# Row-tile loads and squares moved on ScalarE, attention weights cast straight into SBUF, w_up cast in the mixer

## The edit

The loads of x and mem for the squares are issued by ScalarE's own queue, each right after the normalisation that read the same buffer. The squares of block `it+1` are taken at the top of iteration `it`, in iteration 0 after the third tanh, instead of block `it+2` near the end of `it`; DVE's root of iteration 0 moves behind the third gate. The load of a block's residual rows moves from the end of one SyncE iteration to the top of the next. The casts of pool_w and w_out start later. The four attention weights are cast from f32 straight into SBUF at the end of the mixer, wk in two halves, with no copy in HBM; the four casts of w_up are issued in iterations 1 to 4. GpSimd's halo comes before its tree.

```diff
--- before.py
+++ after.py
@@ -82,7 +82,6 @@
     dx1 = nc.dram_tensor("x1", [NSEQ, SEQ, D], F32, kind="Internal").ap()
     dx2 = nc.dram_tensor("x2", [NSEQ, SEQ, D], F32, kind="Internal").ap()
     dwub = nc.dram_tensor("wub", [NFF * 128, 2 * D], BF16, kind="Internal").ap()
-    dwb = [nc.dram_tensor("wb%d" % i, [128, KD, D], BF16, kind="Internal").ap() for i in range(4)]
     dout = nc.dram_tensor("out", [NSEQ, SEQ, D], F32, kind="ExternalOutput").ap()
 
     with ExitStack() as st:
@@ -197,11 +196,10 @@
         cst, cwd, cwv, dgx = sig("cst"), sig("cwd"), sig("cwv"), sig("dgx")
         d_vec, d_gain, d_pw, d_gf = sig("d_vec"), sig("d_gain"), sig("d_pw"), sig("d_gf")
         d_win = [sig("d_win%d" % i) for i in range(6)]
-        d_wout, d_wk, d_wqt, d_wv, d_wo, d_wdn = sig("d_wout"), sig("d_wk"), sig("d_wqt"), sig("d_wv"), sig("d_wo"), sig("d_wdn")
+        d_wout, d_wk, d_wqt, d_wv, d_wo, d_wdn = sig("d_wout"), [sig("d_wk0"), sig("d_wk1")], sig("d_wqt"), sig("d_wv"), sig("d_wo"), sig("d_wdn")
         d_gffn, hnf = sig("d_gffn"), sig("hnf")
         d_hT = [sig("d_hT%d" % i) for i in range(4)]
         d_wub = [sig("d_wub%d" % i) for i in range(4)]
-        d_wb = [sig("d_wb%d" % i) for i in range(4)]
         d_xin = [sig("d_xin%d" % i) for i in range(4)]
         d_xr = [sig("d_xr%d" % i) for i in range(4)]
         d_st = [sig("d_st%d" % i) for i in range(4)]
@@ -337,8 +335,9 @@
 
             def keys(b):
                 e.wait_ge(*te.at(("mem", 3)))
-                e.wait_ge(*d_wk.at(0))
                 for c in range(KD):
+                    if c % 4 == 0:
+                        e.wait_ge(*d_wk[c // 4].at(0))
                     bk = bank(("k", c), kted if c % 2 else kte, c)
                     mms(bk[:], [(wk[:, k, c * 128:(c + 1) * 128], memT[:, k, :]) for k in range(KD)]).then_inc(*m_k.ev(c))
                     if c == KD - 2:
@@ -554,34 +553,51 @@
                 e.wait_ge(*fc2.at((b, j, 0)))
                 e.activation(out=aGV[n % NA][:, 0, :], in_=aGV[n % NA][:, 0, :], func=AF.Silu).then_inc(*fsi.ev((b, j)))
 
-            for t in range(8):
-                e.wait_ge(*d_xin[t % 4].at(("mix", t)))
-                square("mix", t, xin[:, t % 4, :])
-                if 1 <= t <= 3:
+            def load_next(b, i):
+
+                if b < NB:
+                    e.wait_ge(*hn.at(("mix", b * 4 - 4 + i)))
+                    e.dma_start(out=xin[:, i, :], in_=mix_rows(dx, b, i)).then_inc(*d_xin[i].ev(("mix", b * 4 + i), 16))
+                elif b == NB:
+                    e.wait_ge(*hn.at(("mix", NB * 4 - 4 + i)))
+                    e.dma_start(out=xin[:, i, :], in_=dmem[i // 2, (i % 2) * 128:(i % 2) * 128 + 128, :]).then_inc(*d_xin[i].ev(("mem", i), 16))
+
+            def squares(b):
+                for i in range(4):
+                    t = b * 4 + i if b < NB else i
+                    ph = "mix" if b < NB else "mem"
+                    e.wait_ge(*d_xin[i].at((ph, t)))
+                    square(ph, t, xin[:, i, :])
+
+            for i in range(4):
+                e.dma_start(out=xin[:, i, :], in_=mix_rows(dx, 0, i)).then_inc(*d_xin[i].ev(("mix", i), 16))
+            for t in range(4):
+                e.wait_ge(*d_xin[t].at(("mix", t)))
+                square("mix", t, xin[:, t, :])
+                if t:
                     normed("mix", t - 1, xin[:, t - 1, :])
-                if t == 3:
-                    normed("mix", 3, xin[:, 3, :])
+                    load_next(1, t - 1)
+            normed("mix", 3, xin[:, 3, :])
+            load_next(1, 3)
             e.wait_ge(*d_gain.at(0))
             e.wait_ge(*d_vec.at(0))
             for it in range(NB):
+                if it:
+                    squares(it + 1)
                 for c in range(4):
                     tanh(it, c)
                     if it >= 2 and c in (1, 2):
                         silu(it - 2, c - 1)
+                    if it == 0 and c == 2:
+                        squares(1)
                 for g in range(4):
                     if it + 1 < NB:
                         normed("mix", (it + 1) * 4 + g, xin[:, g, :])
+                        load_next(it + 2, g)
                     upool(it, g)
                 if it >= 1:
                     conv_sq(it - 1, 0)
                     conv_sq(it - 1, 1)
-                for i in range(4):
-                    if it + 2 < NB:
-                        e.wait_ge(*d_xin[i].at(("mix", (it + 2) * 4 + i)))
-                        square("mix", (it + 2) * 4 + i, xin[:, i, :])
-                    elif it + 2 == NB:
-                        e.wait_ge(*d_xin[i].at(("mem", i)))
-                        square("mem", i, xin[:, i, :])
                 if it >= 1:
                     pscale(it - 1)
             for i in range(4):
@@ -822,7 +838,7 @@
                     if it == 0:
                         table(8 + 2 * c)
                         table(9 + 2 * c)
-                    if c == 1:
+                    if c == (1 if it else 2):
                         if it + 1 < NB:
                             root("mix", (it + 1) * 4, 4)
                         else:
@@ -1037,8 +1053,6 @@
                 load_win(i)
             e.wait_ge(*cst.at("mask"))
             e.wait_ge(*rv.at(("mix", 3)))
-            e.dma_start(out=poolw[:], in_=dpoolw).then_inc(*d_pw.ev(0, 16))
-            e.dma_start(out=w_out[:], in_=dw_out).then_inc(*d_wout.ev(0, 16))
             e.wait_ge(*d_vec.at(0))
             for ct in range(8):
                 e.tensor_tensor(out=convw[:, ct], in0=mask.unsqueeze(1).to_broadcast([128, NJ * 4, 32]),
@@ -1055,20 +1069,24 @@
             e.wait_ge(*cst.at(("head", 3)))
             e.wait_ge(*cwv.at("all"))
             e.wait_ge(*cwd.at("all"))
+            e.dma_start(out=poolw[:], in_=dpoolw).then_inc(*d_pw.ev(0, 16))
+            e.wait_ge(*m_val.at((0, 3)))
+            e.dma_start(out=w_out[:], in_=dw_out).then_inc(*d_wout.ev(0, 16))
             for it in range(NB):
+                if it == NB - 1:
+                    e.wait_ge(*m_pool.at((NB - 1, 3)))
+                    for i in range(2):
+                        e.dma_start(out=wk[:, :, i * 512:(i + 1) * 512], in_=dw_k[:, :, i * 512:(i + 1) * 512]).then_inc(*d_wk[i].ev(0, 16))
+                    e.dma_start(out=wqt[:], in_=dw_qt).then_inc(*d_wqt.ev(0, 16))
+                halo(it)
                 tree(it)
-                halo(it)
                 if 1 <= it <= 4:
-                    src = (dw_k, dw_qt, dw_v, dw_o)[it - 1]
-                    e.dma_start(out=dwb[it - 1], in_=src).then_inc(*d_wb[it - 1].ev(0, 16))
-                elif it in (5, 6):
-                    cast_wup(it - 5)
+                    cast_wup(it - 1)
+            e.wait_ge(*m_conv.at((NB - 1, 3)))
+            e.dma_start(out=wv[:], in_=dw_v).then_inc(*d_wv.ev(0, 16))
+            e.dma_start(out=wo[:], in_=dw_o).then_inc(*d_wo.ev(0, 16))
             e.wait_ge(*m_vw.at((1, 7, 1)))
             e.dma_start(out=wdn[:], in_=dw_down).then_inc(*d_wdn.ev(0, 16))
-            e.wait_ge(*xo.at((6, 1)))
-            cast_wup(2)
-            e.wait_ge(*xo.at((14, 1)))
-            cast_wup(3)
             for b in range(NB):
                 for j in range(NFF):
                     if b % BPS:
@@ -1099,9 +1117,6 @@
                     for q in range(4):
                         e.dma_start(out=yT[q * 32:(q + 1) * 32, 0:4, p * 128:(p + 1) * 128],
                                     in_=ysl[p * 32:(p + 1) * 32, q * 4:(q + 1) * 4, :]).then_inc(*d_y.ev(b, 16))
-
-            def load_mix(b, i):
-                e.dma_start(out=xin[:, i, :], in_=mix_rows(dx, b, i)).then_inc(*d_xin[i].ev(("mix", b * 4 + i), 16))
 
             def load_wup(n):
                 j = n % NFF
@@ -1148,47 +1163,21 @@
                 e.wait_ge(*fin.at((b, i)))
                 e.dma_start(out=rows(dout, b * 4 + i), in_=xb[:, 4 + i, :]).then_inc(*d_sb[4 + i].ev(("out", b), 16))
 
-            load_mix(0, 0)
             e.dma_start(out=vecs[:, 0:V_FW], in_=dvec[:, 0:V_FW]).then_inc(*d_gain.ev(0, 16))
-            for i in range(1, 4):
-                load_mix(0, i)
             e.dma_start(out=vecs[:, V_FW:V_N], in_=dvec[:, V_FW:V_N]).then_inc(*d_vec.ev(0, 16))
-            for i in range(4):
-                e.wait_ge(*hn.at(("mix", i)))
-                load_mix(1, i)
             for it in range(NB + 2):
-                if it == NB:
-                    e.wait_ge(*m_pool.at((NB - 1, 3)))
-                    e.wait_ge(*d_wb[0].at(0))
-                    e.dma_start(out=wk[:], in_=dwb[0]).then_inc(*d_wk.ev(0, 16))
-                    e.wait_ge(*d_wb[1].at(0))
-                    e.dma_start(out=wqt[:], in_=dwb[1]).then_inc(*d_wqt.ev(0, 16))
                 if it >= 2:
+                    for i in range(4):
+                        if it >= 3:
+                            e.wait_ge(*d_st[i].at((it - 3, i)))
```

(19 more changed lines are left out.)

## The program it belongs to

```python
# per sequence of 2048 tokens, D = 1024
u = rmsnorm(x, g_mix) @ w_in                      # 1536 columns
yc = silu(layernorm(causal_conv31(u[:, :512] * sigmoid(u[:, 512:1024]))))
yp = (trailing_mean_2_4_8_16(u[:, 1024:]) - u[:, 1024:]) @ pool_w * pool_scale
x = x + concat(yc, yp) @ w_out                    # mixer
h = rmsnorm(x, g_x); k, v = split(rmsnorm(mem, g_mem) @ w_kv)
x = x + softmax(heads(h @ w_q) @ heads(k).T / 16) @ heads(v) @ w_o   # 256 memory rows
u = causal_conv3(rmsnorm(x, g_ffn) @ w_up)        # 2 x 2816 columns
x = x + (silu(u_gate) * u_val) @ w_down
out = rmsnorm(x, g_final)
```

## Where the time went without the edit

| what | us |
|---|---|
| median of three runs | 1827.36 (1824.57 to 1837.66) |
| the profiled execution's time | 1834.44 |
| its span, on the slowest core | 1832.9 |
| PE busy | 1617.7 (88%) |
| DVE busy | 1201.5 (66%) |
| ACT busy | 835.4 (46%) |
| POOL busy | 533.8 (29%) |

### Profiler output for the unedited kernel

The page is one execution under the profiler, slowest core; times in us unless marked ns, Lnnn a source line. Parts: engine busy times, 40 slices in busy tenths (PEclk is TensorE's granted clock), DMA queues, the critical chain, the costliest instruction groups (busy, mean ns, idle before and its releaser), DMA issues.

```text
span 1832.9 us, 30297 instructions; the slowest of 8 cores (1786.8 to 1832.9 us)
## 1 busy us (share of the span) xinstructions
PE 1617.7 (88%) x8528; PEld 774.8 (42%) x8528; DVE 1201.5 (66%) x2341; ACT 835.4 (46%) x1695; POOL 533.8 (29%) x783
## 2 busy tenths in 40 slices
PE   3579595994798677989999999999999999999997
PEld 1245352551553233434444444444444444444433
DVE  5466375563673554757688778777787677876763
ACT  2343451543342654656465445444454444544431
POOL 5475253550500000000034333433323233342320
PEclk9889798997899888989999999999999999999999
DMA  9355677568574789886665464554645556453422
GB/s 197 80 122 95 155 201 129 165 158 198 161 238 164 171 186 183 194 204 179 191 213 184 116 200 144 157 178 150 206 142 156 175 150 207 145 155 126 141 71 88
DMA packets 170869, 296.68 MB, mean 162 GB/s; under 512 B 111952, under 2 KB 112080, under 8 KB 169040
## 3 DMA queue, kind: packets, MB, share of 16 engines
q1 hardware_dynamic: 168384, 263.67, 47.9%
q0 software_dynamic: 2320, 31.07, 10.6%
HBM read 250.25 MB, written 70.25 MB: 175 GB/s over the span
## 4 chain that ended last, share of the span: by engine, by line
PE 71%; DMA 15%; SPq 5%; DVE 4%; issue 3%; ACT 1%; DVEq 0%; ACTq 0%; POOLq 0%; POOL 0%
PE pmb L271 68%; DMA t<-x 6%; DMA x<-t 4%; DMA t<-t 3%; SPq L1100 3%; PE pmb L319 2%; SPq L1091 2%; DMA t<-mem 2%; PE ptb L389 1%; PE ptb L279 0%; ACT t L472 0%; DVE t L750 0%; DVE t L659 0%; DVE t L685 0%; DVE t L661 0%
## 5 line engine op out<-in xcount | busy, mean ns | idle before, releaser
L271 PE MATMUL pmb<-t,t 128*128 128x512 bf16 x6816 | 1519.6, 385 | 152.4 <-ACT t L510 67.7
L271 PEld LDWEIGHTS pmb<-t,t 128*128 128x128 bf16 x6816 | 670.8, 99 | 973.2 <-issue 208.3
L788 DVE SCALAR_TENSOR_TENSOR t<-pmb,t,t 128x511 f32<-128x511 f32 x352 | 261.9, 744 | 103.0 <-POOL t L999 80.7
L549 ACT ACTIVATE t<-pmb,t 128x512 f32<-128x512 f32 x352 | 274.9, 784 | 77.5 <-PE pmb L271 77.1
L1007 POOL TENSOR_TENSOR t<-t 128x512 bf16<-128x512 f32 x176 | 231.3, 1314 | 268.8 <-ACT t L555 215.7
L472 ACT ACTIVATE t<-t 128x1024 bf16<-128x1024 f32 x132 | 139.3, 1055 | 342.1 <-DVE t L750 161.4
L791 DVE SCALAR_TENSOR_TENSOR t<-pmb,t,t 128x510 f32<-128x510 f32 x352 | 263.3, 748 | 38.5 <-DVE t L788 2.3
L750 DVE TENSOR_TENSOR t<-pmb,t 128x512 f32<-128x512 f32 x192 | 129.3, 686 | 109.4 <-PE pmb L271 109.3
L999 POOL TENSOR_TENSOR t<-t,t 128x2 f32<-128x2 f32 x264 | 68.5, 259 | 440.0 <-ACT t L549 374.1
L555 ACT ACTIVATE t<-t 128x512 f32<-128x512 f32 x176 | 110.5, 628 | 72.8 <-DVE t L791 72.6
L548 ACT COPY t<-pmb 128x2 f32<-128x2 f32 x264 | 41.5, 157 | 172.2 <-PE pmb L271 171.3
(11 more groups left out here) (84 smaller groups left out, 883.3 us busy)
## 6 DMA issues: line engine op xcount, KB each, us to landing
t<-wub SPq DMA_DIRECT2D x176, 512.0 KB, 4.3
t<-x SPq DMA_DIRECT2D x160, 512.0 KB, 5.9
x<-t SPq DMA_DIRECT2D x64, 512.0 KB, 5.4
out<-t SPq DMA_DIRECT2D x32, 512.0 KB, 5.8
wub<-w_up POOLq DMA_DIRECT2D x4, 2816.0 KB, 22.3
t<-t SPq DMA_DIRECT2D x256, 32.0 KB, 1.9
t<-wb SPq DMA_DIRECT2D x4, 2048.0 KB, 14.1
t<-w_down POOLq DMA_DIRECT2D x1, 5632.0 KB, 34.3
```

Of the source, the lines that this page charges most:

```text
L271: ins = e.matmul(out, lhsT=l, rhs=r, start=(i == 0), stop=(i == n - 1))
L549: e.activation(out=aGV[n % NA][:, xi, :], in_=bk[:], func=AF.Identity, scale=vcol(V_FW + ch * 3 + 2), bias=vcol(V_FB + ch)).then_inc(*fa.e ...
L788: e.scalar_tensor_tensor(out=a[:, 1:512], in0=bk[:, 0:511], scalar=vcol(V_FW + ch * 3 + 1), in1=a[:, 1:512], op0=ALU.mult, op1=ALU.add).th ...
```

## On the chip

Run time went down by 1.3%.

The changed kernel takes 1805.78 us in the median of six runs, the kernel before 1832.51 us in six runs beside it. The ratio is 0.9866, with a 95% interval of 0.9823 to 0.9909. That is about 25 us gained, where 77 were forecast, and 1805.78 lies above the range.

The account below looks back on a forecast made before the run. The mixer was taken as bound by TensorE in every other iteration, by a chain of transfers in the rest. 1827 - 68 - 8 - 8 - 10 + 18 = 1751; predicted 1750 us, range 1718 to 1792.

Parts of the forecast that it names:

- 67.7 us of waiting for ScalarE's eviction of the pool projection: Mixer: TensorE's three waits at L510, 67.7 us in all, should go with earlier loads and squares behind the eviction.
- 18 us for all that comes back: Mixer: 18 us added back for the stores-to-shuffle chain, larger w_up casts and weights cast late.
- 3 us for each of six iterations: Mixer: charge for fitting stores, first shuffle and larger casts into iterations of some 45 us; 18 us, late weights included.
- The rival named in the forecast: Mixer: transfers are the limit, late rows move the wait to the tanh; near 1850 us, no chance of its own.
- About 8 us more: Mixer: estimated gain from 56 matmuls no longer taking 14.98 us instead of 12.25 after each of three waits.
- The start: Start: first tanh no longer waits behind eight squares; 8 us of its 11.7 us taken as gain.
- The attention: Attention: two casts of w_up leave it, put at 10 us gained, a guess that no profile row carried.
- The setup: Before the attention: weights cast late, charged inside the 18 us with no size of their own.
- the weights came too late: Before the keys: late weight casts, part of the transfer-limit case ending near 1850 us; no chance of its own.

## Review

### Why the prediction was wrong in its size

The direction was right: faster was forecast, and the kernel is about 25 us faster. The size was not: 1750 us were forecast, and 1805.78 us measured.

- **The main cause.** The wait that the change removes was a symptom, and its cause stayed: casts by GpSimd's queue make the stores of x1 land late, and SyncE holds what TensorE needs next behind those stores. The forecast said that 67.7 us of waiting for ScalarE's eviction of the pool projection "should go", and charged 18 us for all that comes back. The wait did go, to nothing; but the mixer became only 4.1 us shorter in the median of the cores (373.0 to 368.9 us). The loads and squares alone made it 13.1 us shorter, the rest of the change with its larger casts 9.2 us longer. In the changed kernel a store beside a cast took up to 32.16 us to land, SyncE issued the shuffle that TensorE needs only after it, and TensorE waited 17.01 us for that shuffle. With three of the four w_up casts left out, and the order of all lists unchanged, the three intervals between convolutions that follow the missing casts went to 46.6 to 47.0 us on all cores, from 48 to 66 us, the stores landed in 2.7 to 5.5 us (medians of the cores) in place of 6.9 to 21.4, and the mixer took 331.0 us. With the four casts only moved to later, the iterations that they had left took 46.6 to 46.9 us on all cores. The same stores had landed in 15.5 to 26.5 us in the kernel before, beside the casts of the attention weights, and its list had the same order. The term that failed is the charge: "3 us for each of six iterations" and the weights. On the slowest core the four intervals that follow a cast took 57.1 + 64.1 + 48.6 + 66.2 = 236.0 us, 49.6 us more than four at 46.6 us, and the setup grew by another 14.7 us in the median. In the first of the four the excess of 10.5 us is mostly slower matmuls, at a granted clock of 0.81, and not waiting. The rival named in the forecast, that the transfers are the limit, had the right cause and the wrong place: not the rows for the squares came late, but the stores and, behind them, the shuffle.
- **Both halves of that cause were tried.** With the shuffle issued ahead of the residual loads, so that it no longer stood behind the landing of the stores, the mixer took 355.5 us: 13.4 us of the 37.9 us between the changed kernel and the one with a single cast. Not all of the 13.4 us need be the order's: the four cores of the changed kernel that did not run at the lower granted clock had a median mixer of 361.3 us, 5.8 us above 355.5. The rest goes with the load: in that run the DMA share was 1.00 and 1.02 on two cores from 130 to 175 us, with TensorE idle for some 9 to 11 of 45 us. The Trainium skill, "DMA: Bandwidth & Descriptors", section "Issuing engines are not separate DMA queues", says that transfers begun by different engines end up on the same DMA engines and interleave. The trace agrees: a shuffle of 32 KB pieces landed 26.76 us after its last issue beside two casts on another engine's queue, against 3.08 us in an iteration of the mixer.
- **The slowest core was read as all cores.** Of the eight cores before, four waited for the eviction between 42.3 and 67.7 us, and four between 19.3 and 22.5 us; the latter waited instead for the shuffle. From the kernel before, waits from 0 to 620 us on core 1, whose span was 1787.8 us:

```profile
PE pmb L271 <- DMA t<-t: 33.8, 5, 11.9
PE pmb L271 <- ACT t L510: 19.3, 2, 13.4
```

  So the wait for the shuffle was already there, 26.1 to 34.3 us on these four cores, and could have been seen before the change. Much of the gain lies in the slowest core: 1832.9 to 1801.2 us, against a median of 1806.75 to 1789.95 us.
- **The clock.** "About 8 us more" for slow matmuls after the waits was tied to the waits. With a wait of 17.01 us still there, 56 matmuls behind it again took 14.72 us and not 12.25; so this gain did not come where a wait stayed.
- **The start** was forecast 8 us shorter and became 8.4 us shorter (107.5 to 99.1 us); with the loads and squares alone it was 10.4 us. TensorE's wait for the tanh, the term's reason, went from 15.8 us in two waits to 4.3 us in one on the slowest cores. But without the new loads and squares, with the rest of the change alone, the start was 5.3 us shorter as well; the two do not add up, so the size was met in part by luck.
- **The attention** was guessed 10 us shorter, and became 16.3 us shorter (263.9 to 247.6 us). With the two late casts put back into it, it took 278.6 us. So the same two casts cost 31.0 us there, and 19.0 us in the kernel before (263.9 us, against 244.9 us with the casts changed alone); why was not tested.
- **The setup** was charged inside the 18 us and grew by 14.7 us (123.7 to 138.4 us), most of the 18 us by itself. With the casts of wv and wo held until the shuffle of block 6 had landed it was 128.8 us. For these 9.6 us not the weights came too late, as the forecast feared, but the shuffle beside them; the other 5.1 us stay open.

In medians of the cores, then: -8.4 at the start, -4.1 in the mixer, +14.7 in the setup, -16.3 in the attention and -1.1 behind it are -15.2 us, near the 16.8 us between the medians of the spans; the median of a sum is not the sum of the medians. What the change gained is mostly the casts' way out of the attention and a shorter start; what it lost is that the same casts now hold up the mixer, and the weights' casts the setup.

### What to carry to other kernels

Before counting a wait as gain, ask what made its releaser late, and whether another consumer waits on the same thing: here stores landed late beside a background transfer, loads and shuffles stood behind them in one list, and a freed engine ran into the next of them. Look at a second core: where half of the cores wait under another name (on core 1 33.8 us for the shuffle and 19.3 us for the eviction, against 9.3 and 67.7 us on the slowest core), removing one name is not removing the cause. Price a bulk transfer by what its neighbours take beside it (on the slowest cores 16.4 us in place of 5.5 us for a store) and not by its own time to landing, and try it in each stage where it could run.

### What the runs showed of the hardware

In the changed kernel cores 0, 1, 4 and 5 had a granted clock of 0.79 to 0.81 from 130 to 175 us, in a stretch in which TensorE was busy for 42.5 to 43.5 of 45 us, while the other four cores stood at 0.89 to 0.92 and were busy less. 0.81 is a mean over the stretch, but it was not a change between the two levels of 1.2 and 2.4 GHz: the same group of eight matmuls took 2.27 us each time on core 1, and 1.89 us on core 6 at the same time, as on core 1 itself from 267 to 316 us at a granted clock of 1.00. First the stretch of core 1, then such a group on core 1 and on core 6:

```profile
core 1: us, PE busy (x) PEld busy (x) DVE busy (x) ACT busy (x) POOL busy (x), PEclk, DMA share, GB/s
130.00:175.00 45.00, 43.54 (x299) 24.77 (x298) 23.86 (x33) 15.51 (x27) 25.41 (x28) 0.81 0.81 138
...
147.05 2.27 PE L269 MATMUL pmb<-t,t 128*128 128x512 bf16 x8
...
138.99 1.89 PE L269 MATMUL pmb<-t,t 128*128 128x512 bf16 x8
```

On core 1 the groups still took 2.27 us at 204 us; then TensorE waited 7.56 us for the shuffle, and from 225 to 240 us the granted clock was 0.94.

This lower clock was the first rival for the missing gain. It may carry a part: the four cores with it had mixers of 371.4 to 379.9 us, the other four of 355.5 to 366.4 us. It does not carry the rest. The four cores without it were still well above the 325.1 to 335.1 us of the run with one cast, in which three intervals on all cores reached 46.6 to 47.0 us. And with the shuffle ahead of the residual loads, cores 2 and 3 were at 0.79 in that stretch, and their mixers took 352.4 and 361.6 us, within the 351.9 to 362.7 us of the other six. Why some cores get this level in some executions, always two neighbours together in these, stays open.
